# A hybrid GLA and RWKV-7 block: the GLA own stage in rounded weight parts, and the two last stages as one block

**Profiler page.** How to read it: one execution, slowest core, us unless ns; L and a number is a source line. 1 busy time by engine, 2 the same in 40 slices (tenths; PEclk the granted TensorE clock), 3 DMA queues, 4 the chain that set the end, 5 groups by cost and what they waited for, 6 DMA issues and landing times. The chain is left out here.

```text
span 1019.7 us, 36700 instructions; the slowest of 8 cores (990.5 to 1019.7 us)
## 1 busy us (share of the span) xinstructions
PE 926.5 (91%) x16525; PEld 759.2 (74%) x16525; DVE 558.4 (55%) x1314; ACT 491.3 (48%) x1142; POOL 66.9 (7%) x61
## 2 busy tenths in 40 slices
PE   4999999986999998999999999899997998879897
PEld 3887888785888887888888888788885554346675
DVE  4855320016645586656675656766563223149997
ACT  6735320024345555555666456744652212147885
POOL 0000000001000000000000000000000000014343
PEclk9999998876778999999999999999995899989999
DMA  9202226302000011000120000000004229988890
GB/s 277 79 1 93 73 83 247 129 1 68 22 3 4 4 50 44 5 3 4 30 65 4 3 4 24 25 4 4 4 5 166 85 84 303 326 304 302 299 345 39
DMA packets 13052, 92.15 MB, mean 90 GB/s; under 512 B 2656, under 2 KB 4320, under 8 KB 8416
## 3 DMA queue, kind: packets, MB, share of 16 engines
q1 hardware_dynamic: 12896, 89.81, 25.9%
HBM read 89.28 MB, written 0.52 MB: 88 GB/s over the span
## 5 line engine op out<-in xcount | busy, mean ns | idle before, releaser
L949 PE MATMUL r_ps<-hT_high,r_w_parts 128*128 128x256 f32 x1024 | 240.2, 310 | 16.1 <-ACT r_work L1228 15.4
L949 PEld LDWEIGHTS r_ps<-hT_high,r_w_parts 128*128 128x128 f32 x1024 | 180.7, 202 | 24.5 <-issue 15.0
L949 PE MATMUL r_ps<-hT_low,r_w_parts 128*128 128x256 f32 x512 | 150.3, 293 | 1.1 <-issue 1.1
L949 PEld LDWEIGHTS r_ps<-hT_low,r_w_parts 128*128 128x128 f32 x512 | 103.8, 203 | 0.0
L1897 DVE TENSOR_TENSOR t_w_low<-w_tail,t_w_high 128x512 fp32r<-128x512 f32 x96 | 92.6, 1033 | 0.1
L1834 ACT ACTIVATE t_w_high<-w_tail 128x512 fp32r<-128x512 f32 x128 | 73.9, 630 | 12.1 <-PE t_ps L1771 10.5
L1523 DVE COPY_PREDICATED r_inv<-c_pair_mask,r_ps 128x128 f32<-128x128 uint32 x64 | 21.2, 331 | 76.6 <-issue 76.6
L1043 PE MATMUL r_ps<-r_inv,r_belowT 32*32 32x16 f32 x4096 | 49.2, 181 | 12.5 <-issue 9.2
L1808 POOL TENSOR_TENSOR t_w_low<-w_tail,t_w_high 128x512 fp32r<-128x512 f32 x32 | 46.6, 1458 | 197.1 <-ACT t_w_high L1834 197.1
L1300 ACT ACTIVATE r_prod<-r_ps 128x128 f32<-128x128 f32 x64 | 17.8, 278 | 83.6 <-PE r_ps L1043 82.2
L1043 PEld LDWEIGHTS r_ps<-r_inv,r_belowT 32*32 32x32 f32 x4096 | 41.9, 106 | 19.3 <-issue 10.5
(11 more groups left out here) (336 smaller groups left out, 2105.9 us busy)
## 6 DMA issues: line engine op xcount, KB each, us to landing
w_tail<-in_w_tail SPq DMA_DIRECT2D x22, 2048.0 KB, 10.2
w_gla<-in_w_gla SPq DMA_DIRECT2D x8, 2048.0 KB, 8.8
x<-in_x SPq DMA_DIRECT2D x8, 512.0 KB, 13.8
r_spare<-in_w_rwkv_k SPq DMA_DIRECT2D x8, 512.0 KB, 3.6
r_spare<-in_w_rwkv_v SPq DMA_DIRECT2D x8, 512.0 KB, 3.6
r_work<-in_w_gates SPq DMA_DIRECT2D x2, 2048.0 KB, 9.3
r_spare<-in_w_gates SPq DMA_DIRECT2D x2, 2048.0 KB, 11.3
w_wa_al<-in_w_wa_al SPq DMA_DIRECT2D x1, 1024.0 KB, 12.5
```

What stands on the lines that cost most here:

```text
L949: mm = pe.matmul(out[:, pair_cols(j)], x[:, kt, :], y[:, kt, tok], start=kt + n == 0, stop=kt + n == KT + 1)
```

**Old kernel.**

| what | us |
|---|---|
| median of 3 runs (slowest core) | 997.31 (995.81 to 1003.58) |
| profiled execution, slowest core (core 3) | span 1019.7 |
| the same execution, core 7 | span 990.5 |
| core 7: first matmul of the stage after the last stage of RWKV (group norm) | at 814.2 |
| core 7: 32 matmul instructions of gb | 823.25, for 14.00 |
| core 7: 32 matmul instructions of rwkv0, rwkv1 | 838.89, for 13.97 |
| core 7: output issued | at 987.4 |

**Reference program.**

```python
def reference(x, ...):
    for l in range(DEPTH):
        h = _rmsnorm(x, norm_mix[l])
        proj = h @ w_in[l]
        gla_p, rwkv_p, gate_p = _split(proj, (GLA_WIDTH, RWKV_WIDTH, 2 * D_MODEL))

        g_q, g_k, g_v, g_og, g_al = _split(gla_p.astype(f32), GLA_SIZES)
        log_a = jax.nn.log_sigmoid(g_al @ gla_a_w2[l].astype(f32) + gla_a_b[l].astype(f32)) / GLA_GATE_NORM
        o = _gla_chunked(q, k, v, log_a)   # S_t = diag(alpha_t) S_{t-1} + k_t^T v_t, o_t = q_t S_t
        o = o * lax.rsqrt(jnp.mean(o * o, axis=-1, keepdims=True) + GLA_NORM_EPS) * gla_norm[l].astype(f32)
        y_gla = (o.reshape(B, S, GLA_VAL) * jax.nn.silu(g_og)).astype(x.dtype)

        z = rwkv_p.astype(f32)
        z = z + (_token_shift(z) - z) * rwkv_mu[l].astype(f32)
        r, k, v, wl, al, gl = _split(z, RWKV_SIZES)
        ...  # decay, a, normalised kk; gate = sigmoid(gl) @ rwkv_g_w2
        y = _rwkv7_scan(r4, decay, k4, v4, -kk, kk * a4)
        mu = jnp.mean(y, axis=-1, keepdims=True)
        var = jnp.mean(jnp.square(y - mu), axis=-1, keepdims=True)
        y = ((y - mu) * lax.rsqrt(var + RWKV_GN_EPS)).reshape(B, S, RWKV_DIM)
        y = y * rwkv_ln_w[l].astype(f32) + rwkv_ln_b[l].astype(f32)
        bonus = jnp.sum(r4 * k4 * rwkv_r_k[l].astype(f32), axis=-1, keepdims=True) * v4
        y_rwkv = ((y + bonus.reshape(B, S, RWKV_DIM)) * gate).astype(x.dtype)

        ga, gb = _split(gate_p, GATE_SIZES)
        mixed = jax.nn.sigmoid(ga) * (y_gla @ w_branch_gla[l]) + jax.nn.sigmoid(gb) * (y_rwkv @ w_branch_rwkv[l])
        x = x + (mixed @ w_out[l]).astype(x.dtype)

        h2 = _rmsnorm(x, norm_mlp[l])
        x = x + (jnp.square(jax.nn.relu(h2 @ w_up[l])) @ w_down[l]).astype(x.dtype)
    return _rmsnorm(x, norm_final)
```

**Modification.**

`_gla_own` changes from float32 products to three rounded products (high by high, high by low, low by high) for q, v, og and the states; tokens are the stationary operand, weights and GT the moving ones, 512 or 256 columns wide. Weight blocks are split on ScalarE and VectorE in 128x1024 pieces, three pieces deep. The k product of the own tokens moves into `_front`, ahead of the Gram products, and the cumulated decay is a matmul with a constant matrix. The r products stay float32. The ring of `_gla_own` has two buffers in place of three, and GT is evicted as high and low part, by both engines one after the other.

`_rwkv_out` and `_tail` become one block. Its first four weight blocks (gb0, gb1, rwkv0, rwkv1) are loaded in the last rounds of `_rwkv`, between the gate blocks, in buffers laid over those of hT. The rwkv and out products are rounded too, all low parts are written by VectorE in 128x1024 pieces, and GpSimd has no part in it. The row scale of the MLP is applied after the down products.

```diff
--- before.py
+++ after.py
-GLA_RING, TAIL_RING, PARTS = 3, 4, 7
+GLA_RING, TAIL_RING, PARTS = 2, 4, 5
...
-GLA_BLOCKS = ("k", "q", "og0", "og1", "v0", "v1", "r0", "r1")
+GLA_BLOCKS = ("k", "q", "v0", "v1", "og0", "og1", "r0", "r1")
+OWN_PARTS = 3
...
+            keys(PREFIX)
...
-            for k in range(0, KT, 2):
+            for k in range(KT):
                 act.wait_ge(gram.sem, gram.count(f"k{k}"))
-                A(GT[:, k, :], gram_bank[k][:], ACT.Copy, scale=norms[:, k:k + 1]).then_inc(act_g.step(f"{k}"), 1)
...
-            for k in range(1, KT, 2):
-                dve.wait_ge(gram.sem, gram.count(f"k{k}"))
-                V.tensor_scalar(GT[:, k, :], gram_bank[k][:], norms[:, k:k + 1], None, ALU.mult).then_inc(dve_g.step(f"{k}"), 1)
+            for k in range(KT):
+                dve.wait_ge(act_g.sem, act_g.count(f"{k}"))
+                V.scalar_tensor_tensor(GT[1][:, k, :], gram_bank[k][:], norms[:, k:k + 1], GT[0][:, k, :].bitcast(F32), ALU.mult, ALU.subtract).then_inc(dve_g.step(f"{k}"), 1)
...
-                        mm = pe.matmul(bank[b][:, s], w[:, kt, s], h_own[:, kt, 1:], start=kt == 0, stop=kt == KT - 1)
...
-                    mm = pe.matmul(bank[5 + x][:], h_own[:, kt, 1:], w[:, kt, :], start=kt == 0, stop=kt == KT - 1)
...
+            def terms(i, left, w_cols):
+                (high_, low_), (w_high, w_low) = left, w_parts[i % OWN_PARTS]
+                for q in range(2):
+                    k = 2 * order[i][1] + q
+                    for n, (x, w) in enumerate(((high_, w_high), (high_, w_low), (low_, w_high))):
+                        yield x(k), w[:, q, w_cols], k + n == 0, k == KT - 1 and n == 2
+
+            tokens_of = lambda x: lambda k: x[:, k, OWN_T]
+            gram_of = lambda x, h: lambda k: x[:, k, heads[h]]
+
+            def piece(i, out):
+                pe.wait_ge(low.sem, low.count("w", i))
+                for x, w, start, stop in terms(i, (tokens_of(hT_high), tokens_of(hT_low)), slice(0, HALF)):
+                    mm = pe.matmul(out[:], x, w, start=start, stop=stop)
+                if order[i][0][0] == "v":
+                    x_ = int(order[i][0][1])
+                    for h in (2 * x_, 2 * x_ + 1):
+                        for x, w, start, stop in terms(i, (gram_of(GT[0], h), gram_of(GT[1], h)), dv(h)):
+                            mm = pe.matmul(STATES[h][:, 0:GLA_DV], x, w, start=start, stop=stop)
+                mm.then_inc(used.step("w"), 1)
...
+            def split(*items):
+                for i in items:
+                    name, pair = order[i]
+                    w, landed, count = ring.slot(name)
+                    if pair == 0:
+                        act.wait_ge(landed, count)
+                    if i >= OWN_PARTS:
+                        act.wait_ge(used.sem, used.count("w", i - OWN_PARTS))
+                    A(w_parts[i % OWN_PARTS][0][:], w[:, 2 * pair:2 * pair + 2, :], ACT.Copy).then_inc(high.step("w"), 1)
...
+            def split(*items):
+                for i in items:
+                    name, pair = order[i]
+                    dve.wait_ge(high.sem, high.count("w", i))
+                    w_high, w_low = w_parts[i % OWN_PARTS]
+                    V.tensor_tensor(w_low[:], ring.slot(name)[0][:, 2 * pair:2 * pair + 2, :], w_high[:].bitcast(F32), ALU.subtract).then_inc(low.step("w"), 1)
...
+                if n == 1:
+                    sp.wait_ge(pf.sem, pf.count("k", LAST_U))
+                    sp.wait_ge(pv.sem, pv.count("v", LAST_U))
+                if n >= 1:
+                    tail_ring.load(sp, n - 1)
+            tail_ring.load(sp, TAIL_RING - 1)
...
+def _weight_order():
+    halves = lambda *names: [(name, pair) for first in (0, 2) for name in names for pair in (first, first + 1)]
+    whole = lambda name: [(name, pair) for pair in range(KT // 2)]
+    order = whole("rwkv0") + whole("rwkv1") + halves("out0", "out1") + halves("up0", "up1")
+    for name in TAIL_BLOCKS[TAIL_BLOCKS.index("up2"):]:
+        order += whole(name)
+    return order
...
+            def piece(i, out, x, k0=0, first=True, last=True):
+                pair = order[i][1]
+                pe.wait_ge(low.sem, low.count("w", i))
+                w_high, w_low = w_parts[i % PARTS]
+                for q in range(2):
+                    k = 2 * pair + q
+                    for n, (y_, w) in enumerate(((x[0], w_high), (x[0], w_low), (x[1], w_high))):
+                        mm = pe.matmul(out[:], y_[:, k0 + k, :], w[:, q, :], start=first and k + n == 0, stop=last and k == KT - 1 and n == 2)
+                mm.then_inc(used.step("w"), 1)
...
+            def split(i):
+                name, pair = order[i]
+                dve.wait_ge(high.sem, high.count("w", i))
+                w_high, w_low = w_parts[i % PARTS]
+                V.tensor_tensor(w_low[:], weights.slot(name)[0][:, 2 * pair:2 * pair + 2, :], w_high[:].bitcast(F32), ALU.subtract).then_inc(low.step("w"), 1)
...
+            for i in range(3, len(order)):
+                split(i)
                 for e in es:
+                    if i == TURN_MIX[e]:
+                        mixed(e)
+                    if i == TURN_MIX[e] + 2:
+                        turned("mixT", mixT, e)
+                    if i == TURN_H2[e] + 1 - e:
+                        residual(e)
+                    if i == TURN_H2[e] + 2:
+                        turned("h2T", h2T, e)
+                        if e:
+                            row_scale()
+                for b in range(UPS):
+                    if i == last_of(f"up{b}") + HIDDEN_TURN - 1:
+                        hidden_of(b)
+                    if i == last_of(f"up{b}") + HIDDEN_TURN + 2:
+                        hidden_turned(b)
...
-                sp.wait_ge(pe_s.sem, pe_s.count({"v0": "state0"}.get(GLA_BLOCKS[n - GLA_RING], GLA_BLOCKS[n - GLA_RING])))
...
+                sp.wait_ge(low.sem, low.count("w", last_of(GLA_BLOCKS[n - 2])))
...
-        @block.gpsimd
-        def _(pool):
-            for j, name in enumerate(MLP_BLOCKS):
-                w, landed, count = weights.slot(name)
-                pool.wait_ge(landed, count)
-                for q in by_pool:
-                    w_high, w_low = part(j, q)
-                    pool.wait_ge(high.sem, high.count(f"{q}", j))
-                    nc.gpsimd.tensor_tensor(w_low[:], w[:, q, :], w_high[:].bitcast(F32), ALU.subtract).then_inc(low["pool"].step(f"{q}"), 1)
...
-            def split(j, qs):
-                w, landed, count = weights.slot(MLP_BLOCKS[j])
-                dve.wait_ge(landed, count)
-                for q in qs:
-                    dve.wait_ge(high.sem, high.count(f"{q}", j))
-                    w_high, w_low = part(j, q)
-                    V.tensor_tensor(w_low[:], w[:, q, :], w_high[:].bitcast(F32), ALU.subtract).then_inc(low["dve"].step(f"{q}"), 1)
...
+            seq.close()
+            tail_tiles = [outer.enter_context(nc.sbuf_tensor(f"w_tail{i}", [P, KT, HALF], F32, side="right")) for i in range(TAIL_RING)]
```

More of the change, by code:

```diff
@@ L537, in _, with _gla_own @@
             dve.wait_ge(dve_g.sem, dve_g.count(f"{KT - 1}"))
-def _gla_own(nc, sems, d, h_own, gla_al, ring, aw, GT, y_gla, r_own, r_mu, first, cst):
-    ones, H = cst["ones"], GLA_HEADS
+def _gla_own(nc, sems, d, hT_high, hT_low, h_own, gla_al, ring, aw, GT, k_own, w_parts, silu, y_gla, r_own, r_mu, first, cst):
+    own_sums, ident, H, KT2 = cst["own_sums"], cst["ident"], GLA_HEADS, KT // 2
+    spare, lora2, w_in, lora2_in = first
     with ExitStack() as ctx:
[L544 to L548, removed]
+        sb = lambda n, s=(P, HALF), dt=F32: ctx.enter_context(nc.sbuf_tensor(n, list(s), dt))
+        room, scores, r_raw = sb("o_room", (P, 5, HALF)), sb("o_scores", (P, H, P)), sb("o_r_raw", (P, RWKV_PAIRS, 1 + P))
+        gain, e_mid, ss, rs, eps, touch = sb("o_gain", (P, GLA_DV)), sb("o_e_mid", (P, H)), sb("o_ss", (P, H)), sb("o_rs", (P, H)), sb("o_eps", (P, 1)), sb("o_touch", (P, 1))
+        az = down = room[:, 0, :]
+        la = q_up = room[:, 1, :]
+        up, r_diff = room[:, 2, :], room[:, 2, :]
+        kT, qT = room[:, 3, :], room[:, 4, :]
+        junk = room[:, 3, 0:GLA_DV]
+        y = room[:, 0:2, :]
+        v, state = spare[:, 0:2, :], spare[:, 2:4, :]
@@ L554, in _gla_own @@
-        dve_s = Steps(nc, sems, "o_dve", ["eps", "zero", "min", "la", "cum", "mid", "from_mid", "k", "q", "half0", "silu0", "half1", "silu1", "scores",
-                                          "r_diff"] + [f"r{p}" for p in range(RWKV_PAIRS)] + ["n0", "n1", "y0", "y1"])
+        WIDE = GLA_BLOCKS[1:6]
+        order = [(name, pair) for name in WIDE for pair in range(KT2)]
+        last_of = lambda name: order.index((name, KT2 - 1))
+        high, low, used = (Steps(nc, sems, f"o_{n}", ["w"]) for n in ("high", "low", "used"))
@@ L558, in _gla_own @@
-        R_BANKS = (4, 6, 7)
-        by_head = lambda x: x[:].rearrange("p (h t) -> p h t", h=H)
```

(132 more changed lines are left out.)

669 lines of the change are left out of this document (298 added, 371 removed).

**After the run.** Change in run time: -3.5%.

The changed kernel took 963.56 us (median of 4 runs, 961.17 to 968.06) beside 998.75 us (995.81 to 1003.58): ratio 0.965, 95% interval 0.9595 to 0.9704. The profiled execution took 961.17 us, its slowest core 959.0 us.

A forecast was written before the change was run, and what follows sets the result against it. The end was taken as bound by float32 TensorE, then by VectorE in the MLP, the own stage by TensorE. 997 us less 30 us at the end and 4 us elsewhere gave 963 us, range 946 to 982 us.

The forecast's parts named there:

- the gain of the MLP: MLP in the end part: about 89 us instead of 92.6 + 11 us, a gain of 13 us.
- that of the own stage and its front: Own stage, bound by TensorE, and front: little gain, about 4 us left from the shorter norm and fewer clock dips.
- The end part, forecast as 30 us of gain: From the group norm to the last instruction: about 30 us gained, bound first by float32 TensorE, then by VectorE.
- the stretch ahead of it: Rwkv and out blocks before the MLP: ready weights, norm hidden behind gb and fewer barriers give 18 to 20 us.
- less 3 us in RWKV: RWKV's gate blocks queue behind the early tail weight blocks, costing 3 us.
- The sum: MLP on VectorE: sixty-four pieces of 1216 ns and some 11 us for hidden tiles make about 89 us.
- TensorE's side: MLP on TensorE: 384 products at 0.22 us, 86 us with the transposes.
- close behind the sum: DMA after gb0: 18 blocks of 2 MB take 120 us at 306 GB/s, so little more gain can come.
- pay 5 us in the front: Front, ahead of the own stage: the added k product costs 5 us.
- the pace of the 96 state products of 256 columns: Own stage: weight loads of 195 ns each pace the rounded state products, 20 us against 14 us in float32.
- The ring of two buffers: Own stage: the two-buffer ring adds some 5 us of waits.
- The way to slower: MLP low parts: if DMA traffic causes the 1034 ns, wide pieces cost 2.07 us, total about 1030 us; slower 0.04.

**Why the prediction was right.**

The forecast was 963 us with a range of 946 to 982; 963.56 us were measured, a ratio of 0.965 (0.9595 to 0.9704). The direction and the larger place were right. That the number came out to the microsecond is in part luck: the gain of the MLP was forecast some 9 us too high, that of the own stage and its front 7 us too low.

**The main cause.** The part after RWKV fell from 178.2 to 151.6 us (median of the cores), 26.6 of the 35.2 us. With only this part changed it took 151.8 us; with only the own stage changed it took 177.4 us. Half of it is the early loading of four 2 MB weight blocks: with the loads put back to the start of the part it took 164.7 us. There ScalarE waited 15 to 20 us for the first weight block that it splits, and all of the 13.1 us were lost before the first up product; the MLP took 100.0 us with and without the early loads. The rest, 13.5 us, comes with the rounded rwkv and out products (0.68 us for three rounded ones against 0.83 us in float32), the norm beside the gb product, one barrier less and low parts at 1221 ns per 128x1024; how it divides among these was not measured.

**The end part, forecast as 30 us of gain.** Of these, 13 us were to come from the MLP, 18 to 20 us from the stretch ahead of it, less 3 us in RWKV. Ahead of the MLP it came as forecast: from the norm to the first up product 45.7 us on core 7 (799.7 to 845.4), 65.0 us before (814.2 to 879.15), 19.3 us less. The MLP was to take 89 us in place of 104, a step that failed: from its first to its last product it took 100 us (845.4 to 945.4 us), 104 before (879.15 to 983.6). The sum took VectorE's total work for the limit, as if work of one half could be done in the other. The up half took 53.4 us and the down half 46.6 us, and each has a limit of its own. The down half is paced by TensorE, 38.23 us / 162 = 0.236 us a product with no gap, while VectorE's 32 low parts need only 39 us there. In the up half each of the eight weight blocks took 6.72 us although VectorE needs 6.25 and TensorE 5.95 us. TensorE's side was mis-sized too: 86 us are 384 products at 0.224 us alone; eight turnings of 0.45 us make it near 90.

In the up half the chain of waits goes round TensorE, ScalarE, VectorE and back, because ScalarE, working its queue in order, stood before a turned tile (a hidden tile that TensorE transposes) for up to 1.9 us at a time (12.5 us in eight waits). With that instruction two pieces later the block took 6.40 us; with one in four of VectorE's low parts cut short as well, still 6.40 us, and ScalarE waited for no weight block. So neither VectorE's amount of work nor the DMA holds the block. What the chain of both these kernels passes through once per block is ScalarE's wait for the relu's input (11.6 us in eight), and the pieces of one round add up to the 6.40 us; a kernel with the relu moved was not tried.

**The early loads.** The forecast put them, the overlap of the norm and the barriers into one term of 18 to 20 us and took DMA to be "close behind the sum", 18 blocks in 120 us. A limit by the rate it never was: even without early loads, with DMA at a share of 0.99 nearly to the end, the MLP was as long as with them. What the early loads save is the wait for the first blocks. Their price, gate blocks queued behind weight blocks in RWKV, was forecast as 3 us. RWKV took 582.2 to 586.8 us in the four kernels with the new own stage and early loads, 579.1 and 581.7 us in the two without. That fits 3 us but does not show it, as the cores of one kernel differ by 14 us.

**The own stage, forecast to gain about 9 us and pay 5 us in the front.** It went from 89.9 to 74.0 us, and the front grew by 4.9 us: a net 11.0 us, not 4. The step that failed is the pace of the 96 state products of 256 columns. I took the 195 ns of a weight load's record for the time between two, 20 us in all; they ran at 0.12 us each, 11.5 us in all, about half of the 0.228 us of a product of 512 columns. This term alone is 8 us. The ring of two buffers, put at 5 us, cost at most 2.2 us: that long TensorE waited for a block, once, at the r products. The Trainium skill, "TensorE: Matmul & The Clock Gate", section "LDWEIGHTS (loading the stationary operand)", gives columns / 1.2 in ns for a load, an estimate of 107 ns for 128 columns; the spacing of 0.12 us from one pair to the next is much nearer to that than the record of 0.19 us. Whether the load or the product sets it, no run here separates.

**RWKV, forecast to change only by the 3 us.** Its code is the same but for the loads. In the profiled executions it was 11 us shorter, with the new own stage alone too (581.7 us), and not with the new end part alone (592.7 us). The granted clock goes with it: 0.956 before and 0.957 with the new end part alone, 0.970 and 0.971 in the two others, and single cores of the changed kernel range from 591.9 us at 0.957 to 578.2 us at 0.982. The gaps of TensorE put down to "issue" fell from 11.2 to 7.9 us in the first five sixths of RWKV (medians of the cores), which bears 3 us, and about cancels the 3 us of queueing. What makes the gaps and the lower clock, and how much of the 11 us is real, stays open: front -4.9, own stage 15.9 and end part 26.6 us already make 37.6 us, the 988 us of the median core in two other executions of the kernel before (994.7 in a third) less the 951 us after.

**The way to slower.** The fear was that the mean of 1034 ns of a low part came from DMA traffic, which would have made a wide piece 2.07 us and the kernel 1030 us. It took 1221 ns with DMA at 1.00. The trace of before had the answer: its 1034 ns are 65 low parts of 0.68 us, under the same traffic, and 31 of about 1.78 us, beside GpSimd's 32. GpSimd's use of the same operands was the cost.

**What to carry to other kernels.**

Where a stage begins with weights that have to be streamed, loading the first blocks in the stage before takes the first wait away: 13 of 26.6 us here, with the cheaper arithmetic already in place, for a price of some 3 us, which the runs fit but do not show. A busy DMA is no limit in itself: at a share of 0.99 it cost the MLP nothing, and the whole loss lay in one wait at the start. Take the pace of matmuls from their start times or from a count in a full stretch, never from the length of a record. Look at the shortest and the median beside a mean: 1034 ns were instructions of 0.68 and 1.78 us. The busy shares of a pipeline give a lower bound, and for each half by itself: an engine that works its queue in order and waits there for a later stage turns it into a round trip, and taking work off the busiest engine then returns little.

**What the runs showed of the hardware.**

- A 128x1024 low part on VectorE took 1221 ns (1207 to 1227) with DMA at a share of 1.00. Of 96 low parts of 128x512 on a core where GpSimd wrote 32 others, 65 took 0.68 us and 31 took 1.63 to 1.80 us.
- Rounded products of 128x256 follow each other at 0.12 us, though their weight loads are recorded as 0.19 us; of 128x512 at 0.228 us in the up half and 0.236 us in the down half, at a granted clock of 1.00 in both.
- The same code of RWKV had 11.2 us of "issue" gaps on TensorE behind one own stage and 7.9 us behind the other (medians of the cores), and a granted clock of 0.956 and 0.971.
